# Moving the code-alignment directive of TensorE's instruction stream from ahead of each expert stage to just ahead of the branch behind it

## The edit

The directive ahead of the expert stage goes away, and one with another offset is put behind the stage, directly ahead of the load of the flag and the branch. It stands once per layer, four times in all, and only in TensorE's stream. No matmul, wait or transfer is changed.

```diff
@@ -37,9 +37,6 @@
-
-
-BRANCH_SLOT = 68
 GU = 4
 QU = GU + FC
 
@@ -1239,8 +1236,9 @@
                 keep_busy(1, FILLS.bank["logits", l])
                 free(("moe banks", l))
-                pe.addr_align(256, offset=BRANCH_SLOT, max_nops=0)
                 experts(l)
+
+                pe.addr_align(256, offset=128, max_nops=0)
                 runs = more_path(pe, l, runs, experts_more)
                 if l < DEPTH - 1:
                     free(("xT", 2 * l + 1, 0, 0))
```

## The program it belongs to

```python
for layer in range(DEPTH):                       # DEPTH = 4
    mixed = (forgetting_attention, hgrn2, short_conv)[layer % 3](x, ...)
    x = layer_norm(DEEPNORM_ALPHA * x + mixed, ...)
    ffn = hierarchical_moe(x, ...)
    x = layer_norm(DEEPNORM_ALPHA * x + ffn, ...)

def hierarchical_moe(x, ...):
    ...   # top-1 group of 4, then top-2 of its 8 experts -> gates (tokens x 32)
    hg = jnp.einsum('btd,edf->btef', x, w_gate)
    hu = jnp.einsum('btd,edf->btef', x, w_up)
    h = jax.nn.silu(hg) * hu * gates[..., None]
    return jnp.einsum('btef,efd->btd', h, w_down)
```

## Baseline

| | |
|---|---|
| time, median of 3 runs | 1446.1 us (1444.65 to 1446.62) |
| profiled execution: its own time, its span | 1446.62 us, 1444.7 us |
| granted TensorE clock, mean over the span | 0.986 of 2.4 GHz |
| TensorE matmuls busy | 1307.5 us, 91% of the span |
| VectorE, ScalarE, GpSimd busy | 25%, 21%, 7% |
| DMA, mean rate | 334 GB/s |
| chain that ended last | TensorE 76%, DMA 14%, VectorE 5%, ScalarE 3%, issue 1% |

### One profiled run, no edit

The page is one execution under the profiler, slowest core; times in us unless marked ns, Lnnn a source line. Parts: engine busy times, 40 slices in busy tenths (PEclk is TensorE's granted clock), DMA queues, the critical chain, the costliest instruction groups (busy, mean ns, idle before and its releaser), DMA issues.

```text
span 1444.7 us, 18537 instructions
## 1 busy us (share of the span) xinstructions
PE 1307.5 (91%) x7726; PEld 738.6 (51%) x7726; DVE 368.1 (25%) x941; ACT 303.9 (21%) x755; POOL 97.9 (7%) x178
## 2 busy tenths in 40 slices
PE   8999988979999999888789999888799999988875
PEld 7855534333564765343338866343338765533421
DVE  1442411012625843111111133111112451311103
ACT  0232322112222312212112002222111251222210
POOL 2222000000000620000000000000001130000000
PEclk9999999999999999999999999999999999999998
DMA  9657699999835029999999837999999355899995
GB/s 321 264 215 295 235 428 427 427 428 416 361 117 212 22 100 420 429 426 428 428 425 360 378 134 267 429 427 427 428 426 363 147 233 233 314 428 427 427 428 246
DMA packets 36775, 481.94 MB, mean 334 GB/s; under 512 B 4416, under 2 KB 4736, under 8 KB 6864
## 3 DMA queue, kind: packets, MB, share of 16 engines
q1 hardware_dynamic: 35424, 478.12, 80.2%
q0 software_dynamic: 1120, 2.09, 0.7%
q10 hardware_dynamic: 144, 0.46, 0.1%
HBM read 479.54 MB, written 1.05 MB: 333 GB/s over the span
## 4 chain that ended last, share of the span: by engine, by line
PE 76%; DMA 14%; DVE 5%; ACT 3%; issue 1%; POOL 1%; another core or an unknown queue 0%; SPq 0%; DVEq 0%; POOLq 0%
PE psum L804 15%; PE psum L1103 12%; DMA ring<-in_units 10%; PE psum L835 8%; PE psum L863 8%; PE psum L1063 7%; PE psum L1135 6%; PE psum L1143 6%; DMA memory<-in_units 3%; ACT memory L1268 2%; PE psum L763 1%; PE psum L843 1%; PE psum L1224 1%; DVE memory L1980 1%; PE psum L769 1%
## 5 line engine op out<-in xcount | busy, mean ns | idle before, releaser
L804 PE MATMUL psum<-memory,ring 128*128 128x256 f32 x1024 | 224.1, 381 | 2.3 <-DMA ring<-in_units 1.8
L804 PEld LDWEIGHTS psum<-memory,ring 128*128 128x128 f32 x1024 | 195.3, 191 | 30.0 <-DMA ring<-in_units 2.1
L1063 PE MATMUL psum<-memory,x 128*128 128x128 f32 x1024 | 133.6, 285 | 35.3 <-ACT memory L1268 35.0
L1063 PEld LDWEIGHTS psum<-memory,x 128*128 128x128 f32 x1024 | 122.1, 195 | 74.2 <-issue 70.8
L1143 PE MATMUL psum<-memory 128*128 128x512 f32 x240 | 119.0, 618 | 42.9 <-DVE memory L1980 22.8
L1103 PE MATMUL psum<-ring,memory 128*32 128x512 f32 x1152 | 135.0, 608 | 14.0 <-DMA ring<-in_units 13.9
L1268 ACT ACTIVATE memory<-psum,affine_t 128x128 f32<-128x128 f32 x312 | 117.3, 457 | 140.3 <-PE psum L1063 132.8
L1975 DVE TENSOR_TENSOR memory<-memory,psum 128x256 f32<-128x256 f32 x32 | 13.5, 421 | 460.7 <-ACT memory L1458 460.7
L863 PE MATMUL psum<-ring,memory 128*128 128x512 f32 x256 | 112.4, 594 | 1.4 <-DVE memory L1551 0.9
L1103 PE MATMUL psum<-memory 128*32 128x512 f32 x896 | 103.5, 602 | 4.0 <-DMA memory<-in_units 4.0
L1143 PEld LDWEIGHTS psum<-memory 128*128 128x128 f32 x240 | 40.6, 189 | 124.3 <-DVE memory L1980 49.5
(11 more groups left out here) (235 smaller groups left out, 1189.5 us busy)
## 6 DMA issues: line engine op xcount, KB each, us to landing
ring<-in_units SPq DMA_DIRECT2D x129, 2048.0 KB, 25.3
memory<-in_units SPq DMA_DIRECT2D x88, 2048.0 KB, 25.0
memory<-in_units SPq DMA_DIRECT2D x16, 1024.0 KB, 27.3
ring<-in_units SPq DMA_DIRECT2D x4, 512.0 KB, 9.1
memory<-in_const SPq DMA_DIRECT2D x3, 448.0 KB, 30.6
x<-in_x SPq DMA_DIRECT2D x2, 512.0 KB, 4.2
out<-x SPq DMA_DIRECT2D x2, 512.0 KB, 2.6
memory<-in_tables SPq DMA_DIRECT2D x1, 576.0 KB, 31.7
```

The costliest lines, as they stand in the source:

```text
L804: last = nc.tensor.matmul(bank(key, T, s * T), w[:, 2 * m + s, k, :], xT[:, k, :], start=(k == 0), stop=(k == KD - 1))
L1063: last = nc.tensor.matmul(psum[:, to, (at + i) * P:(at + i + 1) * P], x[:, c, k * P:(k + 1) * P], sel[:, par, c, :], start=(c == 0), stop= ...
```

## Expected

It took a weight transfer to bound the stage behind the old jump and ScalarE's late x the transposes behind the experts. With 0.2 us gained and nothing added for the new jump, it forecast 1446.0 us, range 1443.5 to 1451.5.

## Timing with the edit

The edit cost 0.68% of the run time.

| | before | after |
|---|---|---|
| time, median | 1445.38 us (1443.17 to 1446.62, 4 runs) | 1454.12 us (1452.35 to 1455.94, 4 runs) |
| ratio after / before | | 1.0068, 95% interval 1.0055 to 1.0081 |
| profiled execution: its own time, its span | 1446.62, 1444.7 us | 1454.19, 1452.3 us |

The kernel is slower by 8.7 us between the medians of four runs each. The record has 19 runs of the kernel after in all (1452.35 to 1458.73 us, median 1455.06), and the ratio of 1.0068 fits these better.

The account below looks back on a forecast made before the run.

Parts of the forecast that it names:

- The gain of 0.2 us ahead of the experts: Ahead of the experts, before the first gather: removing the old jump gains 0.2 us counted, under 0.8 us for four layers.
- a weight transfer of 46.17 us: The stage behind the old jump was said to end on this transfer, absorbing most of the old jump's gain.
- The new jump costs as the old one, 0.20 us, and is hidden: Behind the experts, at the branch: the new padding jump takes the old jump's 0.20 us, hidden, so nothing was added.
- double step: Third layer's end: padding crosses a block boundary, so two blocks are entered within a few instructions; a stall only in the rival.
- the rival: Second block late at one or two layer ends: some 5 us stop, 2 to 4 beyond slack, about 1452 us; slower 0.26.
- A delay of up to 3.3 us postpones dummy matmuls alone: Behind the experts: a delay up to 3.3 us, from dummy matmuls' start to transposes' start, only makes the dummy matmuls late.

## Review

### Why the prediction was wrong

The forecast was no change, 1446.0 us with 1443.5 to 1451.5; measured were 1454.12 us against 1445.38, a ratio of 1.0068.

**The main cause.** In the third layer, the padding ahead of the branch crosses from one block of 256 slots into the next, and the branch, three slots on, crosses into the one behind that. TensorE stands still for 5.50 us until that block has come in beside saturated weight traffic (371 to 392 GB/s, DMA share about 1), and then runs the three dummy matmuls that stand ahead of the transposes at the granted clock of 0.50, for 5.46 us and not 2.75. The next mixer starts 7.98 us later, counted from the stage's last additions. The gap follows where the block boundaries are put; the arrival of a block itself is not drawn in a trace. Without the directive in that one layer the kernel took 1448.67 us, at 1.0010 times the kernel before; with the two crossings moved some 9 us apart 1446.90 us, at 1.0000.

**The gain of 0.2 us ahead of the experts: right, and too small to matter.** The gap of 0.20 us ahead of the first gather is gone. The row that the prediction named for its absorption, a weight transfer of 46.17 us, ends at 1038.2 us, 42 us ahead of the stage's last additions, and so isn't the stage's end. What absorbs the gain is a later wait for weights: the kernel after was 1.59 us ahead just before the gather, 1.87 at it, and 1.58 at the last down projection, where both kernels waited for weights (1.11 us before, 1.20 after).

**"The new jump costs as the old one, 0.20 us, and is hidden": the step that failed.** It was right for two layers (0.33 us and none) and wrong for the third, with 5.50 us. The row that it was taken from shows a jump into the next block with the stage's first matmuls behind it, far from any further boundary; the new one is followed by a branch into yet another block. The prediction had counted just that, a double step in the third layer, and still carried the price of the single step into the sum. It left the double step to the rival, with a chance of 0.26 for slower. No row of the kernel before priced a double step, but the counted layout said that it would happen, and in which layer. So the term that was put at nothing measured 7.98 us.

**"A delay of up to 3.3 us postpones dummy matmuls alone": wrong in its reading of the rows.** The slack was taken as the time from the start of the dummy matmuls to that of the transposes. The dummy matmuls stay ahead of the transposes in TensorE's order and have to run whatever the time is: of the 3.3 us only the last 0.58, for which TensorE waited for x, is free. With the dummy matmuls left out at this one end, the stalled kernel took 1451.84 us, 1.0036 times the kernel before where the change as it is has 1.0068, and the mixer began 4.87 us sooner. Work that keeps an engine warm is no slack once the delay stands in front of it.

**The rival had the mechanism; its number came near partly by luck.** It said a stop of some 5 us (5.50 measured), 2 to 4 us beyond the slack at each of two ends, and a clock that may fall, 1452 us. There was one end with 7.98 us, so that two errors offset each other: one end too many, and too low a price for each. The price was too low in two terms: of the slack of 3.3 us only 0.58 was free, and the fall of the clock, which had no price, cost 2.7 us in the dummy matmuls. Some 40 us later 128 matmul passes took 29.41 us and not 27.72, with the clock at 0.65 for a while; whether that belongs to the stop isn't shown.

**What the block's arrival depends on.** What counts is how long ago the block ahead of it was entered. With the branch moved to slot 220 and its target two blocks on, gaps of 6.46 to 6.54 us came at all three ends (1471.24 us, one run). With the target one block on but 14 slots from its end, the dummy matmuls ran on time and a gap of 1.9 to 2.5 us came two transposes later (1461.42 us). In these runs the late block could be used 7.5 to 8.5 us after the stage's last additions began. In the kernel before 90 slots lie between the branch's target and the next block, which is about ten matmuls into the mixer: 1087.53 + 10 x 0.43 = 1091.8 us in the third layer, an estimate from the timeline (128 passes, or 64 matmuls, take 27.72 us). That is 11.9 us behind the additions' start at 1079.96, and no gap appears. The load of the flag, which the branch waits for, doesn't explain the gap: the kernel after has it at the same slot in the first two layers, with 0.33 us and none, and where the target was 14 slots from the end of its block the gap came behind the branch and the dummy matmuls.

The Trainium skill, Runtime: NRT & Kernel Launch, section Instruction fetch mechanics, says that an engine's code comes in blocks of 16 KiB and that a taken branch whose target isn't in the current window of two pages has to wait for a fetch by DMA. The runs agree in three points: 68 packets of 16.3 KB, the free branch into the next block in the kernel before, and some 6.5 us for a branch over a whole block. In one they differ, and there the measurement decides: the changed kernel's late branch goes only into the next block and still cost 5.50 us, as the block that it leaves had itself just been entered. The same section calls the cost of crossing a block boundary mostly hidden. With the two crossings 9 us apart that held (ratio 1.0000); with both within a few instructions it did not (5.50 us).

### What to carry to other kernels

Ahead of a change that moves code, lay the stream out in blocks of 256 slots (four for a float32 matmul, two for a transpose in this kernel) and look at each jump for the number of boundaries it crosses and for the slots left behind its target. Beside full DMA queues, leave some 9 us of work between two entries into new blocks, a padding jump counting as an entry (here 9 us were enough, and the late blocks could be used 7.5 to 8.5 us after the last additions began); a directive that pads to a fixed slot is safe in one place and not in another, since its padding can itself cross a boundary. And count work that only keeps an engine warm as part of the path when the delay stands ahead of it: what is free is the wait behind it, here 0.58 us and not 3.3.

### What was not expected of the hardware

Entering a block of code too early cost 0.94 us of standing still at one place where the DMA engines were idle (0 to 7 GB/s), and 5.50 to 6.54 us at layer ends, where they were full (371 to 392 GB/s in the changed kernel), for the same 16.3 KB. By the counted layout TensorE, with 68 blocks of code in its stream, was in these runs ready for no more than the block after the one that it ran.

The granted clock fell to 0.50 right behind the gap of 5.50 us, and its mean was 0.65 again for some 4 us about 40 us later. With the directive gone from the third layer, where the gap was 1.04 us, the same stretch of 128 passes again took 29.41 us. All five profiles with a gap at the third layer's end have this slower stretch (29.1 to 30.7 us), and the three without one don't (27.72 us). That is a link and no cause: a low clock also came without such a stop, as the 0.68 in 1073 to 1078 us of the kernel before. Why the clock dips there, with TensorE busy almost all the time between, stays open.
